# Input-projection weights in four large transfers, columns in order of use, and new costs in the list scheduler's model

### Which function is being tuned?

```python
h = _rms(x, norm_w)                       # x: (16384, 1024) prompt, (128, 1, 1024) sample
z = h @ w_in                              # 1024 x 2304: q 512 | k 128 | v 128 | g_a 512 | u 512 | g_p 512
q, k = _rms(q, q_norm_w), _rms(k, k_norm_w)          # per head of 64; 8 q heads, 2 kv heads
a = softmax([q k^T / 8 in a window of 128, sink])[..., :-1] @ v     # blocks of 128 queries, 256 keys
d = mean of u over the last 2 / 4 / 8 / 16 positions - u            # 4 groups of 128 channels
p = (d @ w_pool[group]) * pool_scale
y = x + concat(a * silu(g_a), p * silu(g_p)) @ w_out                # 1024 x 1024
# the sample rows attend to cache_k, cache_v; new caches and pool states are outputs too
```

### Which lines change?

The columns of w_in are permuted on the host so that they lie in the order k, v, u, q, g_a, g_p, and are loaded in four groups (6, 4, 4 and 4 blocks) where there were nine of two blocks. In G1, v comes before q. The scheduler's model gets a single DMA channel of 220 GB/s for the transfers that are given a size (`nb`), a delay of 0.15 us between engines, and other durations for matmuls, activations and masks. The work of each instruction, the buffers and the waits on data are as before; the order on every engine can differ, as it is computed from the model.

```diff
+    DMA_BW = 220e3
+    XLAT = 0.15
...
             if op.dma is not None:
                 busy = self.ISSUE.get(e, 0.1)
-                op.t0, op.t1 = stt, stt + busy + op.c
+                if op.nb:
+                    beg = max(stt + busy + 1.5, dma_free)
+                    dma_free = beg + op.nb / self.DMA_BW
+                    op.t0, op.t1 = stt, dma_free + 0.5
+                else:
+                    op.t0, op.t1 = stt, stt + busy + op.c
...
             for s_ in succ[i]:
-                if op.t1 > est[s_]:
-                    est[s_] = op.t1
+                t_ = op.t1 + (self.XLAT if ops[s_].eng != e else 0.05)
+                if t_ > est[s_]:
+                    est[s_] = t_
...
-        CP = lambda n: n / 1950.0 + 0.02
-        CA = lambda n: (n + 335) / 1200.0
+        CP = lambda n: n / 2100.0 + 0.02
+        CA = lambda n: (n + 130) / 1200.0
...
-        WGROUPS = [(4, 6), (10, 12), (12, 14), (0, 2), (2, 4), (6, 8), (8, 10), (14, 16), (16, 18)]
+        WGROUPS = [(0, 6), (6, 10), (10, 14), (14, 18)]
...
-                  w=[f"wing{gi}"], dma=f"wing{gi}", c=2.0 + (j1 - j0) * 4.0)
+                  w=[f"wing{gi}"], dma=f"wing{gi}", nb=(j1 - j0) * 128 * 1024 * 4)
...
-                      r=gate, w=[f"wout{hh}"], dma=f"wout{hh}", c=18.0)
-            S.add("pool", lambda e: e.dma_start(out=ckb[:], in_=ck.rearrange("b j d -> j b d")), r=["wout1"], w=["ckb"], dma="ckb", c=8.0)
+                      r=gate, w=[f"wout{hh}"], dma=f"wout{hh}", nb=2 << 20)
+            S.add("pool", lambda e: e.dma_start(out=ckb[:], in_=ck.rearrange("b j d -> j b d")), r=["wout1"], w=["ckb"], dma="ckb", nb=3 << 20)
...
-            S.add("sp", lambda e: e.dma_start(out=X[0:rows, :], in_=src_ap), w=[rx], dma=rx, c=4.0)
+            S.add("sp", lambda e: e.dma_start(out=X[0:rows, :], in_=src_ap), w=[rx], dma=rx, nb=rows * DM * 4)
...
             G1.append(lambda: proj_k(hs_, TT, 128 + t0, last))
+            G1.append(lambda: proj_v(hs_, TT, 1 + ti * 4, last))
             for c in range(4):
                 G1.append(lambda c=c: proj_q(c, hs_, TT, qs))
-            G1.append(lambda: proj_v(hs_, TT, 1 + ti * 4, last))
```

More of the change, by code:

```diff
@@ L32, with __init__ @@
 class _Op:
-    __slots__ = ("eng", "fn", "r", "w", "dma", "deps", "waits", "inc", "val", "seq", "c", "tbl", "t0", "t1")
-    def __init__(self, eng, fn, r, w, dma, c, tbl):
+    __slots__ = ("eng", "fn", "r", "w", "dma", "deps", "waits", "inc", "val", "seq", "c", "tbl", "t0", "t1", "nb")
+    def __init__(self, eng, fn, r, w, dma, c, tbl, nb=0):
         self.eng, self.fn, self.r, self.w, self.dma = eng, fn, r, w, dma
-        self.c, self.tbl = c, tbl
+        self.c, self.tbl, self.nb = c, tbl, nb
         self.deps = ()
@@ L54, in __init__, with add @@
         self.ops = []
-    def add(self, eng, fn, r=(), w=(), dma=None, c=None, tbl=0):
+    def add(self, eng, fn, r=(), w=(), dma=None, c=None, tbl=0, nb=0):
         if c is None:
             c = self.DEFC["sp"] if dma is not None else self.DEFC[eng]
-        self.ops.append(_Op(eng, fn, tuple(r), tuple(w), dma, c, tbl))
+        self.ops.append(_Op(eng, fn, tuple(r), tuple(w), dma, c, tbl, nb))
     def _deps(self):
@@ L96, in _list_schedule @@
         cur_tbl = 0
+        dma_free = 0.0
         order = []
@@ L382, in load_late_weights @@
                                                            in_=w_out_v[:, hh * 4:(hh + 1) * 4, :]),
-                      r=gate, w=[f"wout{hh}"], dma=f"wout{hh}", c=18.0)
-            S.add("pool", lambda e: e.dma_start(out=ckb[:], in_=ck.rearrange("b j d -> j b d")), r=["wout1"], w=["ckb"], dma="ckb", c=8.0)
-            S.add("pool", lambda e: e.dma_start(out=cvb[:], in_=cv.rearrange("b j d -> j b d")), r=["wout1"], w=["cvb"], dma="cvb", c=8.0)
+                      r=gate, w=[f"wout{hh}"], dma=f"wout{hh}", nb=2 << 20)
+            S.add("pool", lambda e: e.dma_start(out=ckb[:], in_=ck.rearrange("b j d -> j b d")), r=["wout1"], w=["ckb"], dma="ckb", nb=3 << 20)
+            S.add("pool", lambda e: e.dma_start(out=cvb[:], in_=cv.rearrange("b j d -> j b d")), r=["wout1"], w=["cvb"], dma="cvb", nb=3 << 20)
         cnt = {"xb": 0, "hn": 0, "xr": 0, "ysb": 0, "zb": 0}
@@ L408, in x_stage @@
                                                        H[0:rows, k * 128:(k + 1) * 128], identb[0:rows, 0:rows]),
-                      r=[rh, "cstb"], w=["B3"], c=0.08)
+                      r=[rh, "cstb"], w=["B3"], c=0.1)
             S.add("dve", lambda e: e.tensor_copy(
@@ L446, in proj_k @@
             rows = min(T, 128)
-            bank, rb = inproj(4, hT_slot, T)
+            bank, rb = inproj(0, hT_slot, T)
             if T == NSMP:
@@ L454, in proj_q @@
         def proj_q(c, hT_slot, T, qs):
-            bank, rb = inproj(c, hT_slot, T)
+            bank, rb = inproj(6 + c, hT_slot, T)
             qk_norm(bank, rb, T, C_QW, qTn[qs][:, c, 0:T], f"qTn{qs}")
@@ L460, in proj_v @@
             rows = min(T, 128)
-            bank, rb = inproj(5, hT_slot, T)
+            bank, rb = inproj(1, hT_slot, T)
             vT_, rvT = (vTf, "vTf") if T > NSMP else (vTfs, "vTfs")
@@ L479, in proj_u @@
         def proj_u(g, hT_slot, T, ucol0, halo=False):
-            bank, rb = inproj(10 + g, hT_slot, T)
+            bank, rb = inproj(2 + g, hT_slot, T)
             if T == NSMP:
@@ L491, in proj_ga @@
         def proj_ga(c, hT_slot, T):
-            bank, rb = inproj(6 + c, hT_slot, T)
+            bank, rb = inproj(10 + c, hT_slot, T)
             dst, rd = (sga, "sga") if T > NSMP else (sgas, "sgas")
@@ L511, in attn_scores @@
                         start=True, stop=True, tile_position=(64 * h, 0)),
-                        r=["kTn", f"qTn{qs}"], w=[f"B{4 + h}"], c=0.14)
+                        r=["kTn", f"qTn{qs}"], w=[f"B{4 + h}"], c=0.16)
                 pt = PT[2 * cp + h]
@@ L516, in attn_scores @@
                     out=pt[:].rearrange("p a c q -> p (a c q)"), in_=sb_[:], func=AF.Exp, scale=0.125),
-                    r=[f"B{4 + h}"], w=[rpt], c=0.7, tbl=1)
+                    r=[f"B{4 + h}"], w=[rpt], c=0.55, tbl=1)
                 mp = 2 if first else 1
@@ L520, in attn_scores @@
                     out=pt[:, 0], in0=pt[:, 0], in1=maskb[:, mp:mp + 1, :].to_broadcast([128, 2, 128]),
-                    op=ALU.mult), r=[rpt, "cstb"], w=[rpt], c=0.66)
+                    op=ALU.mult), r=[rpt, "cstb"], w=[rpt], c=0.72)
                 S.add("pool", lambda e, pt=pt: e.tensor_tensor(
                     out=pt[:, 1], in0=pt[:, 1], in1=maskb[:, 0:1, :].to_broadcast([128, 2, 128]),
-                    op=ALU.mult), r=[rpt, "cstb"], w=[rpt], c=0.66)
+                    op=ALU.mult), r=[rpt, "cstb"], w=[rpt], c=0.72)
         def attn_pv(bi, cp, vblk):
@@ L534, in attn_pv @@
                         onesb[:, 0:64], pt[:, pc], start=(pc == 0), stop=(pc == 1),
-                        tile_position=(0, 64 * h)), r=[rpt, "onesb"], w=["B7"], c=0.14)
+                        tile_position=(0, 64 * h)), r=[rpt, "onesb"], w=["B7"], c=0.2)
                 for ci in range(2):
@@ L542, in attn_pv @@
                             start=(pc == 0), stop=(pc == 1), tile_position=(0, 64 * h)),
-                            r=[rpt, "Vall"], w=["B6"], c=0.08)
+                            r=[rpt, "Vall"], w=["B6"], c=0.07)
         def attn_epi(bi):
@@ L606, in out_block @@
                         start=(m == 0), stop=(m == 7)),
-                        r=[rmx, f"wout{m // 4}"], w=[f"B{bk}"], c=0.28 if not smp else 0.28)
+                        r=[rmx, f"wout{m // 4}"], w=[f"B{bk}"], c=0.26)
             rs_ = cnt["xr"] % 1
@@ L612, in out_block @@
             XR, Y = xr[rs_], ysb[ys_]
-            S.add("sp", lambda e: e.dma_start(out=XR[0:rows, :], in_=x_src), w=[f"xr{rs_}"], dma=f"xr{rs_}", c=4.0)
+            S.add("sp", lambda e: e.dma_start(out=XR[0:rows, :], in_=x_src), w=[f"xr{rs_}"], dma=f"xr{rs_}", nb=rows * DM * 4)
             for nh in range(2):
@@ L619, in out_block @@
                     r=[f"B{bk}", f"xr{rs_}"], w=[f"ysb{ys_}"], c=0.65)
-            S.add("sp", lambda e: e.dma_start(out=y_dst, in_=Y[0:rows, :]), r=[f"ysb{ys_}"], dma=f"ysb{ys_}", c=4.0)
+            S.add("sp", lambda e: e.dma_start(out=y_dst, in_=Y[0:rows, :]), r=[f"ysb{ys_}"], dma=f"ysb{ys_}", nb=rows * DM * 4)
         def B_steps(ti):
@@ L877, in _col_perm @@
 def _col_perm():
-    p = []
+    p = list(range(512, 768))
+    p += list(range(1280, 1792))
     for c in range(4):
         p += list(range(c * 64, c * 64 + 64)) + list(range((c + 4) * 64, (c + 4) * 64 + 64))
-    p += list(range(512, 768))
     for c in range(4):
         p += list(range(768 + c * 64, 768 + c * 64 + 64)) + list(range(768 + (c + 4) * 64, 768 + (c + 4) * 64 + 64))
-    p += list(range(1280, 2304))
+    p += list(range(1792, 2304))
     return np.array(p)
```

### Where does the old version spend its time?

How to read it: one execution, slowest core, us unless ns; L and a number is a source line. 1 busy time by engine, 2 the same in 40 slices (tenths; PEclk the granted TensorE clock), 3 DMA queues, 4 the chain that set the end, 5 groups by cost and what they waited for, 6 DMA issues and landing times.

```text
span 427.0 us, 5998 instructions; the slowest of 8 cores (420.8 to 427.0 us)
## 1 busy us (share of the span) xinstructions
PE 313.8 (73%) x1865; PEld 150.1 (35%) x1865; DVE 145.6 (34%) x224; ACT 169.3 (40%) x332; POOL 147.5 (35%) x190
## 2 busy tenths in 40 slices
PE   0203367896498889959886997798879989979635
PEld 0102333442243334434332443434324445444211
DVE  0501144400144721226544222363632143455211
ACT  2502068635176512176863114658431245550000
POOL 7000000203876423048636210747443046680000
PEclk9999999998599999976999999589999995556896
DMA  7999999994900014333000335000005310000434
GB/s 190 275 143 247 162 191 199 183 158 66 96 2 0 2 48 150 103 97 104 0 2 1 100 103 192 2 6 2 6 2 155 141 56 2 7 2 3 151 102 148
DMA packets 23310, 38.44 MB, mean 90 GB/s; under 512 B 5855, under 2 KB 15359, under 8 KB 23231
## 3 DMA queue, kind: packets, MB, share of 16 engines
q1 hardware_dynamic: 8207, 30.06, 23.6%
q0 software_dynamic: 15072, 8.00, 16.0%
HBM read 37.38 MB, written 11.21 MB: 114 GB/s over the span
## 4 chain that ended last, share of the span: by engine, by line
PE 38%; another core or an unknown queue 16%; POOL 14%; DMA 9%; DVE 7%; ACT 6%; issue 6%; SPq 0%; DVEq 0%; POOLq 0%; ACTq 0%
PE B L419 15%; PE B L604 11%; DMA wout<-w_out 5%; DMA xr<-xh 4%; PE B L532 4%; POOL PT L522 4%; POOL PT L519 3%; POOL pta L569 3%; PE B L540 2%; PE B L508 2%; POOL ptb L569 2%; POOL win L371 2%; ACT PT L515 2%; DVE dT L576 2%
## 5 line engine op out<-in xcount | busy, mean ns | idle before, releaser
L419 PE MATMUL B<-hT,win 128*128 128x512 bf16 (+2 forms) x768 | 153.3, 341 | 36.3 <-DMA win<-w_in 26.5
L419 PEld LDWEIGHTS B<-hT,win 128*128 128x128 bf16 x768 | 64.0, 102 | 107.8 <-issue 51.9
L519 POOL TENSOR_TENSOR PT<-PT,cstb 128x256 bf16<-128x256 bf16 x64 | 45.7, 714 | 81.6 <-ACT PT L515 79.2
L604 PE MATMUL B<-wout,mixT 128*128 128x512 bf16 x256 | 64.7, 404 | 10.8 <-DVE ysb L616 8.9
L522 POOL TENSOR_TENSOR PT<-PT,cstb 128x256 bf16<-128x256 bf16 x64 | 46.6, 728 | 9.2
L515 ACT ACTIVATE PT<-B 128x512 bf16<-128x512 f32 x64 | 36.5, 593 | 31.8 <-PE B L508 23.2
L616 DVE TENSOR_TENSOR ysb<-B,xr 128x512 f32<-128x512 f32 (+1 forms) x34 | 23.5, 690 | 74.9 <-DMA xr<-xh 39.2
L532 PE MATMUL B<-PT,onesb 128*64 128x256 bf16 x128 | 31.4, 338 | 16.9 <-POOL PT L522 16.6
L604 PEld LDWEIGHTS B<-wout,mixT 128*128 128x128 bf16 x256 | 25.6, 102 | 45.9 <-issue 21.1
L403 DVE SCALAR_TENSOR_TENSOR hn<-xb,st,nwb_s 128x1024 bf16<-128x1024 f32 (+1 forms) x18 | 24.5, 1360 | 29.6 <-ACT st L401 29.4
L569 POOL TENSOR_TENSOR pta<-uT 128x527 f32<-128x527 f32 x16 | 17.0, 1065 | 42.0 <-ACT uT L485 30.0
(11 more groups left out here) (108 smaller groups left out, 290.2 us busy)
## 6 DMA issues: line engine op xcount, KB each, us to landing
xb<-xh SPq DMA_DIRECT2D x17, 512.0 KB, 8.4
xr<-xh SPq DMA_DIRECT2D x16, 512.0 KB, 4.4
y<-ysb SPq DMA_DIRECT2D x16, 512.0 KB, 2.9
win<-w_in POOLq DMA_DIRECT2D x9, 512.0 KB, 54.6
wout<-w_out POOLq DMA_DIRECT2D x2, 1024.0 KB, 19.0
nks<-ck SPq DMA_DIRECT2D x1, 1016.0 KB, 21.7
nvs<-cv SPq DMA_DIRECT2D x1, 1016.0 KB, 26.3
nwb_s<-nwb SPq DMA_DIRECT2D x1, 512.0 KB, 6.3
```

The lines of the kernel that those rows point to most:

```text
L419: S.add("pe", lambda e, k=k, b_=b_: e.matmul(B[b_][:, 0:T], win[:, k, j * 128:(j + 1) * 128], hT[hT_slot][:, k, 0:T], start=(k == 0), stop ...
L519: S.add("pool", lambda e, pt=pt, mp=mp: e.tensor_tensor(out=pt[:, 0], in0=pt[:, 0], in1=maskb[:, mp:mp + 1, :].to_broadcast([128, 2, 128]) ...
L604: S.add("pe", lambda e, nh=nh, m=m, bk=bk: e.matmul(B[bk][0:rows, :], mx[:, m, col0:col0 + rows], wout[:, m, nh * 512:(nh + 1) * 512], sta ...
```

### How fast was the old version?

| | |
|---|---|
| profiled execution | 428.65 us; span of its slowest core 427.0 us (all cores: 420.8 to 427.0) |
| busy in the span | PE 313.8 us (73%), ACT 169.3 (40%), POOL 147.5 (35%), DVE 145.6 (34%) |
| DMA | 38.44 MB, mean 90 GB/s; busy share 1.0 to 1.2 from 0 to 75 us, 0.99 from 75 to 100 us |
| PE busy by stretch | 0 to 50 us: 7.7 us; 50 to 75: 17.7; 75 to 100: 23.9; 100 to 150: 35.2; 150 to 350: 171.4 |
| POOL busy by stretch | 24 to 75 us: 0; 75 to 100: 2.2 us; 100 to 150: 32.5 us |

### What did the forecast say?

The prediction took weight transfers at the start and GpSimd's order, where a waiting cache load holds up its computing, as bounds. It summed 431.7 + 1 (halo) - 5 (masks) - 4 (later tiles) to about 424 us, range 409 to 438.

### What happened to the run time?

The edit cost 9.0% of the run time.

The changed kernel takes 470.67 us (median of 11 runs, 468.16 to 483.68) against 430.42 us before (10 runs, the two known at the forecast among them): 1.090 times, 95% interval 1.086 to 1.095. It was forecast at 424 us. The ratio is one of means and leaves out the run of 483.68 us, in which half of the cores had a lower granted clock (0.83 to 0.85 instead of 0.88 to 0.90) and took longer.

A forecast was written before the change was run, and what follows sets the result against it.

The forecast's parts named there:

- Larger transfers carry no more bytes per microsecond: Weight loads at the start: longer rows, about 5 us per 512 KB either way, so no faster total load from coarsening.
- later halo weights cost at most 3 us: Start of tile 0: k, v and u of the halo arrive together near 50 us, costing 0 to 3 us.
- Some masks would be ordered ahead of the waiting cache load: GpSimd in tile 0: 5 to 10 us of masks ahead of the load waiting for w_out, perhaps 5 off the path.
- Costs nearer the measured ones: Three tiles' handoffs between ACT, GpSimd and TensorE: better model costs and an earlier v save 1 to 2 us each.
- The other side: TensorE, tile 0: w_out modelled 20 us early, about 10 us of projections delayed, near 441 us; slower by over 2%: 0.18.

### Why was the prediction wrong?

**What made the kernel slower.** One constant in the scheduler's model: a delay of 0.05 us between an instruction and a successor on the same engine. With it at 0 and all else of the change kept, the kernel takes 421.7 us instead of 470.67; put alone into the kernel before, it makes 494.64 us out of 429.65 (one run, at a granted clock of 0.85 where before had 0.89). The scheduler always takes the instruction that can start first. Eight matmuls that accumulate into one bank form a chain, and with a delay of 0 the next of the chain can start as soon as TensorE is free, so chains stay together. With 0.05 us it can start only a little after that, and any other ready matmul goes first; then that one's successor is held back in turn. The order changes from runs to single matmuls taken in turn.

**Loss one, the larger: changes of tile form.** Scores use 64 rows of the array, the matmuls with the probabilities 64 columns, the projections all of it. Every change from one form to another costs TensorE about 0.11 us: a projection and a 64-column matmul in turn take 0.50 us, in runs 0.215 and 0.055. The changes of form rose from 198 to 625 and TensorE's busy time from 313.8 to 364.6 us for the same 1865 matmuls. With the delay kept but matmuls of one form kept together, busy time fell to 308.0 us and the kernel to 434.4 us: 34 to 36 of the 49 us that the constant costs. Not all busy time is time of the kernel: the two middle tiles, with 287 changes instead of 83, were 8.8 us shorter, as TensorE idled less there (4.3 us instead of 25.2) and had a higher granted clock (1.00 instead of 0.92). The time lies in tile 0 and in the stretch with the last tile's attention and the sample rows, which grew from 74.8 to 95.2 us: of what keeping the forms together gave back, 17.1 us came before the first output and 19.8 after that of the third tile, nothing in between. How much of the last stretch is its lower granted clock (0.68 against 0.75) was not separated. The Trainium skill states a reason for such a price in TensorEngine Tiling (Array Packing), section Tiling Modes, under Key Properties: "Changing tiling mode (not just tile) drains the TensorE". The trace agrees, with 0.11 us a change, and full-width matmuls of two chains in turn, which change no form, cost 0.215 us each as in runs; the drain itself no run here shows.

**Loss two: tile 0.** Matmuls with the probabilities moved ahead of most of tile 0's projections, while GpSimd, which makes their masks, stood at the loads of the sample caches until 103 us. TensorE idled for 14.9 us up to 105 us with 112 projection matmuls done; the kernel before idles for 9.7 us at the same mask, but with 203 done. From 60 to 105 us it ran 103 matmuls, where it was 197 before, and its granted clock was 0.50 from 92 to 116 us. With the cache loads freed from their wait for w_out, the kernel took 461.46 us (one run), 9 us less. With both losses, tile 0's first output left 32 us later.

**The prediction, step by step.**

- *Larger transfers carry no more bytes per microsecond, and later halo weights cost at most 3 us.* Right. With the new columns and groups alone the last weights landed at 78 us instead of 79, and the kernel took 1.000 of before (0.996 to 1.004). Halo weights came at 44 us, not the 50 that was estimated.
- *Some masks would be ordered ahead of the waiting cache load, worth 5 us.* Wrong: the first mask still starts at 103.3 us, right behind the cache loads, and it starts behind them in the kernel without the delay as well (106.1 us, the loads from 96.6).
- *Costs nearer the measured ones take 4 us from the later tiles, so that the sum is 424 us.* This is the step that failed. The model's lines were read as better estimates of durations, and the delay on the same engine, which stood in the diff, was given no term. In a greedy scheduler that takes the earliest start, it is a rule for breaking ties, and it was worth 49 us. Without it the rest of the change measured 421.7 us. That this lies near the 424 of the sum is luck in part, as the 5 us for the masks did not come; which of the other costs brings the 8 us under before was not tried.
- *The other side: matmuls with the probabilities stand ahead of projections and wait until 104 us, about 441 us.* The order and the wait came, to within a microsecond. The reason given for it, a landing of w_out set too early in the model, was not the one that decided: with the changed model and the delay at 0, at least 189 projection matmuls come first instead of 112, and the delay alone, in the model before, brings a wait of 18.9 us there. The larger loss, the changes of form, was not seen at all, though in the trace before a run of seven projections followed by a score (207.14 to 208.76) already took 0.11 us more than seven times 0.215.

### What carries over to other kernels?

When a diff changes a scheduler's model, ask of each constant which ties it breaks, and look at the order that comes out on the busiest engine before any duration: here 0.05 us, a quarter of what one projection takes (0.215 us), turned runs into alternation. Count the changes of tile form in TensorE's order and give each its measured price, as a term of the sum like any other, in the stretches where TensorE is what the others wait for; a greedy choice needs that price too, or a rule to stay with one form. When a busy time rises while the instructions stay the same, compare the starts of neighbours by pairs of kinds, and then ask stretch by stretch whether the busy time became time: here the two middle tiles had 12.2 us more of it and were 8.8 us shorter.

### What did the runs show of the hardware?

The price of a change of tile form was not expected: from the starts at full granted clock, a projection is followed by a 64-column matmul after 0.32 us instead of 0.215, and that one by a projection after 0.18 us instead of 0.055. Single matmuls of whole width from two accumulating chains, in two banks, can alternate at no cost (0.215 us each). At a granted clock of 0.50 the price in microseconds is about the same. The changed kernel, a 64-column matmul in turn with a projection of the 16 sample rows:

```profile
381.23 0.32 PE L549 MATMUL B<-PT,Vall 128*64 128x128 bf16 x1
381.48 0.20 PE L428 MATMUL B<-hT,win 128*128 128x16 bf16 x1
381.60 0.32 PE L549 MATMUL B<-PT,Vall 128*64 128x128 bf16 x1
```

The two take 0.37 us, where in runs at that clock, in the kernel before, they take 0.107 and 0.027 (medians): 0.12 us a change.

Busy time of TensorE hides this: in the changed kernel PE shows as 78% busy, and from 155 to 400 us as 97% (237.65 of 245), with nothing to point at. The Trainium skill, Trainium Kernel Development and Optimization, section Best Practices, advises to judge how far a kernel is from its roofline, the best time its work allows, by the share of peak arithmetic reached (MFU) and by the busy share of weight loads, and not by the busy share of matmuls. The traces agree in part: the share of weight loads is 35% before and after, so it does not take the 50.8 us for work, but their sum rose too, from 150.1 to 163.9 us.
